# Turned sums of the SSM mixing moved into the projection ahead of it, and skip coefficients behind the first mixed half

## The chip, the core and the metric

The kernel runs on one core of a Trainium2 chip, in one launch. The core has TensorE (PE, matmuls into PSUM banks; PEld is its weight load), VectorE (DVE), ScalarE (ACT), GpSimd (POOL), and SyncE (SP), which here only issues DMAs from HBM into SBUF. Each engine works through its own program in order and waits on semaphores that the others raise. The metric is the device time of one execution in microseconds (us).

## The reference, cut to what matters

Two layers of a hybrid backbone over 512 tokens (256 of context, 256 of a latent grid) in four tiles of 128, width 1024. Each layer mixes tokens by retention, by a bidirectional state-space model (SSM) and by attention. The SSM part, per chunk of 128 tokens and per direction:

```
cum = jnp.cumsum(dtc * a, axis=2)
u = jnp.einsum('bcjgs,bcjgh,bcjghp->bcghps', bc, w_state, xdt)      # then a scan over the chunks
lmat = jnp.where(lower_tri, jnp.exp(jnp.where(lower_tri, seg, 0.0)), 0.0)   # seg = cum_i - cum_j
cb = jnp.einsum('bcigs,bcjgs->bcgij', cc, bc)
y = jnp.einsum('bcgij,bcghij,bcjghp->bcighp', cb, lmat, xdt)
y = y + jnp.einsum('bcigs,bcghps,bcigh->bcighp', cc, s_prev, jnp.exp(cum))
y = y + xc * d_skip[..., None]
```

Layer 0 needs all four tiles, layer 1 only the two latent ones (`X_TILES`) in the mixed output.

## The kernel before, in words

A layer is a row of stages, each a block in which all five engines have a program, with a barrier behind it. The change touches two stages that follow each other.

`ssm_project` multiplies the normed tokens by the weights of x, B, C (three column blocks n = 0, 1, 2, each of two weight units), convolves over time, and makes dt, `dta` = dt·a and their sums over the chunk. A weight unit is loaded by SP (`load_unit`), rounded by ACT (`split_hi`, L282), its rest made by POOL (`split_lo`, L290), and then used by three matmuls in place of one (`three`, L309 to L311).

`ssm_mix` first works on halves m = 0, 1, ...: one tile, one group of heads, four of its eight heads. Per half PE spreads differences of cumulative sums into two banks (L1187); ACT copies one bank (L1027) and makes four side factors (L1033); DVE takes the minimum with the other bank (`segments`, L1060); ACT exponentiates (L1037); DVE multiplies by C·B and by the side factor (`mix`, L1066, L1068); and three halves later PE multiplies by x (L1200). Layer 0 has 16 halves, layer 1 has 8. Then follows the recurrence over the chunks, 16 steps (L1125 to L1143 on DVE, L1212 and L1219 on PE). Ahead of the halves stand, in this order: on DVE the rows of dta (L1080), the skip sum, the differences of dt, the hi and lo parts of the turned sums (L1089 to L1092), the spread of two tiles (L1053), and C·B with the skip coefficients (L1098 to L1105); on PE the turning matmuls (L1167), the C·B products (L1172), and a part of the filler.

Two kinds of foreign work are threaded through the slots of this stage (slot m of the halves, then one per step). `Filler` projects the gate z in half pieces, 32 in layer 0 and 16 in layer 1, each of 12 matmuls; a list of weights tells how many fall into each slot, and `Z_HEAD` is the weight of slot 6, the head ahead of the halves: five half pieces in layer 0, three in layer 1. `fill.act(act, 6)` holds ACT's part of this head, the split of the second filler unit first. `modulation(slot)` multiplies the units of the modulation weights (`ada_rows`, L452), 24 in layer 0 and 16 in layer 1, the first in slot 1. SP loads for both, in one order written in the program:

```
fill.load(sp, 6)
for i in range(2):
    load_ada(sp, i)
```

`fill.load(sp, 6)` loads the fourth filler unit in two halves; `load_unit` has each wait for `lo_ready`, the split by POOL of a half of the second filler unit, whose place in the buffer it takes.

Of the kernel before, what the change touches and what calls it, by code (L numbers as in the profile page):

```python
# [22 lines left out]
P = 128  # L23
# [106 lines left out]
def program(nc, t):  # L130

    ctx = ExitStack()
    with ctx:
# [551 lines left out]

        def ssm_project(l, fill):
# [9 lines left out]
            dtT = at("dt_T", [SH, TOK], F32, outT_at + 16384)  # L696
            names = ("acc_set", "conv_done", "u_ready", "turned", "turned_out", "dt_copied", "dt_turned", "dt_act",
                     "dt_dve", "cum_sum", "cum_out", "exps_done", "dt_sum", "group_done")
            (acc_set, conv_done, u_ready, turned, turned_out, dt_copied, dt_turned, dt_act,
             dt_dve, cum_sum, cum_out, exps_done, dt_sum, group_done) = (stage_sem(s) for s in names)  # L700
# [14 lines left out]
            with nc.Block() as block:  # L715
# [64 lines left out]
                def _(dve):  # L780
# [41 lines left out]
                    ins.then_inc(dt_dve, 1)  # L822
                    dve.wait_ge(cum_sum, 1)
                    dve_step(dve, dve.tensor_copy(cums[:, :], ps[7][:, 256:512]))
                    dve.tensor_tensor(wst[:, :], cums[:, 128:256], cums[:, 0:128], ALU.subtract).then_inc(cum_out, 1)
                    conv(1)
                    dve.wait_ge(exps_done, 1)
# [9 lines left out]
                def _(pe):  # L837
                    def turn(i):

                        pe.wait_ge(u_ready, i + 1)  # L840
                        if i >= 2:
                            pe.wait_ge(turned_out, i - 1)
                        for tile in range(NT):
                            last = pe.transpose(ps[5 + i % 2][:, tile * P:(tile + 1) * P],
                                                u_of(i)[:, tile * P:(tile + 1) * P], ident)
                        last.then_inc(turned, 1)

                    norm.turn_first(pe)
                    for n in range(3):
                        if n == 2:  # L850
                            pe.wait_ge(conv_done, 4)
                        for u in range(2):
# [17 lines left out]
                            for k in range(4):  # L870
# [54 lines left out]
        Z_TAIL, Z_HEAD = [0, 0], [6, 6]  # L925
# [4 lines left out]
        def ssm_mix(l, tiles, ada_chunks, fill):  # L930
# [14 lines left out]
            delta = at("dt_delta", [P, 64], F32, work + 34304)  # L945
# [10 lines left out]
            cum_hi = at("cum_hi", [P, TOK], F32R, work + 45056)  # L956
            cum_part = at("cum_part", [P, TOK], F32R, work + 47104)
            cum_lhs = at("cum_lhs", [P, TOK], F32R, work + 49152)
            dta_rows = at("dta_rows", [P, TOK], F32, work + 49152)
            cum_row = at("cum_row", [P, TOK], F32, work + 45056)  # L960
            hp = heads[l]
# [8 lines left out]
            def by_head(a):  # L970
                return a.rearrange("p (h e) -> p h e", h=HG)

            names = ("skipped", "cum_turned", "lhs_ready", "spread_done", "seg_sum", "seg_out", "seg_exp", "mixed",
                     "intra", "intra_out", "weighted", "update", "update_out", "inter", "inter_out", "side_done", "backward", "rows_ready", "cb_sum", "coef_ready")
            (skipped, cum_turned, lhs_ready, spread_done, seg_sum, seg_out, seg_exp, mixed,
             intra, intra_out, weighted, update, update_out, inter, inter_out, side_done, backward, rows_ready, cb_sum, coef_ready) = (stage_sem(s) for s in names)
# [3 lines left out]
            lo_tok = tiles[0] * P  # L980
# [13 lines left out]
            with nc.Block() as block:  # L994
# [24 lines left out]
                def _(act):  # L1019
                    fill.act(act, 6)  # L1020
                    for m in range(slots):
                        if m < halves:
# [6 lines left out]
                            if m == 0:  # L1029
# [5 lines left out]
                            ins.then_inc(side_done, 1)  # L1035
                            act.wait_ge(seg_out, m + 1)
# [10 lines left out]
                def _(dve):  # L1047
# [29 lines left out]
                    for tile in tiles:  # L1077
                        for d in range(2):
                            c = tile * P + 64 * d
                            ins = dve.tensor_copy(dta_rows[:, c:c + 64].rearrange("p (g r h) -> p g r h", g=SG, r=4),  # L1080
                                                  dta[:, d * 64 + tile * SH:d * 64 + (tile + 1) * SH].rearrange(
                                                      "p (g h) -> p g h", g=SG).unsqueeze(2).to_broadcast([P, SG, 4, HG]))
                    ins.then_inc(rows_ready, 1)
                    dve_step(dve, dve.tensor_tensor(skip[:, :], hp[:, 72:88], hp[:, 88:104], ALU.add))
                    dve_step(dve, dve.tensor_tensor(delta[:, :], dtv[:, 0:64], dtv[:, 64:128], ALU.subtract))
                    dve.wait_ge(cum_turned, 1)
                    sel = const("row_sel")
                    c, a, b = ps[0][:, lo_tok:TOK], cum_part[:, lo_tok:TOK], cum_hi[:, lo_tok:TOK]
                    dve_step(dve, dve.tensor_copy(b, c))  # L1089
                    dve_step(dve, dve.scalar_tensor_tensor(a, b.bitcast(F32), sel[:, 0:1], c, ALU.mult, ALU.add))  # L1090
                    dve.tensor_scalar(cum_lhs[:, lo_tok:TOK], a.bitcast(F32), sel[:, 1:2], sel[:, 2:3], ALU.mult, ALU.add)
                    dve.tensor_scalar(cum_row[:, lo_tok:TOK], a.bitcast(F32), sel[:, 2:3], sel[:, 3:4], ALU.mult, ALU.add).then_inc(lhs_ready, 1)  # L1092
                    dve.wait_ge(lhs_ready, 1)
                    for tile in tiles[0:2]:
                        spread_rows(tile)
                    for i in range(len(jobs) // 4):
                        dve.wait_ge(cb_sum, i + 1)
                        dve_step(dve, dve.tensor_copy(cbs[i][:, :, :], ps[4 + i][:, :].rearrange("p (n i) -> p n i", n=4)))  # L1098
# [1862 lines left out]
```

## Time and profile before

| | |
|---|---|
| median of 3 runs | 2847.22 us (2845.05 to 2849.72) |
| the profiled execution | 2845.64 us |
| its span, first to last instruction | 2844.3 us |
| mean granted TensorE clock | 0.966 |
| PE busy | 2616.6 us, 92% |
| DVE, ACT, POOL busy | 1457.9, 1299.1, 762.5 us |
| HBM read | 493.37 MB, 174 GB/s over the span |

The SSM mixing of layer 0 lies at 139.7 to 281 us of the span, that of layer 1 begins at 1433.7. A busy time is no limit by itself: what counts is which engine waits for which at a given place. In a timeline row the bracket tells how long the engine stood idle before the row and which work ended last before it could go on. The granted clock is the share of TensorE's 2.4 GHz that it was given; 0.5 is the lower level of 1.2 GHz.

### The profile page before, as it was taken

How to read it: one execution, taken by the hardware profiler on the slowest of the kernel's cores; microseconds unless marked ns; L12 is line 12 of the kernel's file. 1: busy time of each engine (PE TensorE's matmuls, PEld its weight loads, DVE VectorE, ACT ScalarE, POOL GpSimd, SP SyncE). 2: the span in 40 equal slices, each digit the busy share in tenths (PEclk: the TensorE clock that was granted, in tenths of full speed). 3: DMA queues.
4: the chain of work that ended last, by engine and by line, in shares of the span. 5: the costliest groups of instructions: out<-in, count | busy, mean ns of one | idle time of the engine just before them, and what ended most of it. 6: DMA issues, size and time to landing. Idle time of an engine off the chain costs nothing. (4 is left out here: it accounts for less than half of the span.)

```text
span 2844.3 us, 34994 instructions
## 1 busy us (share of the span) xinstructions
PE 2616.6 (92%) x13281; PEld 2128.3 (75%) x13281; DVE 1457.9 (51%) x1709; ACT 1299.1 (46%) x1677; POOL 762.5 (27%) x346
## 2 busy tenths in 40 slices
PE   6998999999998799998988898887799999999997
PEld 4775778877777688877765787666688888888885
DVE  2476321433522422202465325443788888888886
ACT  2571423321442322223553334253577677777765
POOL 0330443234223244433323545534100000000000
PEclk9999999999999899999989999998799999999998
DMA  7275232123112233322264433412799999999997
GB/s 228 74 234 181 89 89 75 60 89 87 47 54 95 70 93 90 102 78 87 75 211 159 120 96 110 119 60 74 271 363 342 333 372 355 332 353 359 351 327 280
DMA packets 234571, 496.55 MB, mean 175 GB/s; under 512 B 14864, under 2 KB 111408, under 8 KB 234288
## 3 DMA queue, kind: packets, MB, share of 16 engines
q1 hardware_dynamic: 232544, 494.20, 51.1%
q8 instruction: 100, 1.64, 0.2%
q10 hardware_dynamic: 1872, 0.26, 0.1%
q14 instruction: 55, 0.45, 0.0%
HBM read 493.37 MB, written 1.05 MB: 174 GB/s over the span
## 5 line engine op out<-in xcount | busy, mean ns | idle before, releaser
L290 POOL TENSOR_TENSOR unit_lo<-raw_units,unit_hi 128x1024 fp32r<-128x1024 f32 x244 | 589.4, 2438 | 1087.0 <-ACT unit_hi L282 1087.0
L2639 DVE TENSOR_TENSOR moe_unit_lo<-moe_raw,moe_unit_hi 128x2048 fp32r<-128x2048 f32 (+1 forms) x283 | 612.0, 2175 | 103.5 <-ACT moe_unit_hi L2633 100.5
L2633 ACT ACTIVATE moe_unit_hi<-moe_raw 128x2048 fp32r<-128x2048 f32 (+1 forms) x280 | 509.1, 1821 | 218.9 <-PE bank L311 216.8
L282 ACT ACTIVATE unit_hi<-raw_units 128x1024 fp32r<-128x1024 f32 x246 | 246.6, 1052 | 508.3 <-PE bank L311 419.1
L309 PE MATMUL bank<-unit_hi,hT_hi 128*128 128x256 f32 (+1 forms) x1168 | 420.3, 360 | 32.1 <-PEq L1341 13.7
L310 PE MATMUL bank<-unit_lo,hT_hi 128*128 128x256 f32 (+1 forms) x1168 | 399.0, 342 | 0.0
L311 PE MATMUL bank<-unit_hi,hT_lo 128*128 128x256 f32 (+1 forms) x1168 | 398.6, 341 | 0.0
L309 PE MATMUL bank<-moe_unit_hi,xe_T_hi 128*128 128x512 f32 (+1 forms) x768 | 290.4, 378 | 1.1 <-DVE xe_T_lo L2670 1.1
L310 PE MATMUL bank<-moe_unit_lo,xe_T_hi 128*128 128x512 f32 (+1 forms) x768 | 287.0, 374 | 0.0
L311 PE MATMUL bank<-moe_unit_hi,xe_T_lo 128*128 128x512 f32 (+1 forms) x768 | 286.2, 373 | 0.0
L309 PEld LDWEIGHTS bank<-unit_hi,hT_hi 128*128 128x128 f32 x1168 | 225.6, 193 | 79.1 <-issue 42.7
L310 PEld LDWEIGHTS bank<-unit_lo,hT_hi 128*128 128x128 f32 x1168 | 225.9, 193 | 27.8 <-issue 4.1
L311 PEld LDWEIGHTS bank<-unit_hi,hT_lo 128*128 128x128 f32 x1168 | 225.3, 193 | 24.2
L309 PE MATMUL bank<-hT_hi,unit_hi 128*128 128x512 f32 (+1 forms) x544 | 214.7, 395 | 9.2 <-POOL unit_lo L2303 4.7
L310 PE MATMUL bank<-hT_lo,unit_hi 128*128 128x512 f32 (+1 forms) x544 | 212.4, 390 | 0.0
L311 PE MATMUL bank<-hT_hi,unit_lo 128*128 128x512 f32 (+1 forms) x544 | 212.1, 390 | 0.0
L2644 POOL COPY pick_column<-moe_route 128x4 f32 (+1 forms) x9 | 7.3, 813 | 711.4 <-PE bank L2860 695.0
L309 PE MATMUL bank<-unit_hi,outT_hi 128*128 128x512 f32 x384 | 153.7, 400 | 16.3 <-PEq L1273 3.5
L309 PEld LDWEIGHTS bank<-moe_unit_hi,xe_T_hi 128*128 128x128 f32 x768 | 145.1, 189 | 27.0 <-issue 1.3
L311 PEld LDWEIGHTS bank<-moe_unit_hi,xe_T_lo 128*128 128x128 f32 x768 | 144.8, 189 | 26.3
L310 PEld LDWEIGHTS bank<-moe_unit_lo,xe_T_hi 128*128 128x128 f32 x768 | 145.1, 189 | 25.0
L310 PE MATMUL bank<-unit_lo,outT_hi 128*128 128x512 f32 x384 | 152.3, 397 | 0.0
(401 smaller groups left out, 4175.9 us busy)
## 6 DMA issues: line engine op xcount, KB each, us to landing
moe_raw<-in_moe_w SPq DMA_DIRECT2D x224, 1024.0 KB, 7.4
raw_units<-in_w_in SPq DMA_DIRECT2D x160, 512.0 KB, 3.7
moe_raw<-in_moe_w SPq DMA_DIRECT2D x64, 768.0 KB, 4.3
ada_unit<-in_ada_w SPq DMA_DIRECT2D x40, 1024.0 KB, 5.2
raw_units<-in_ffn_w SPq DMA_DIRECT2D x66, 512.0 KB, 3.8
raw_units<-in_w_branch SPq DMA_DIRECT2D x48, 512.0 KB, 3.6
ada_first<-in_ada_w SPq DMA_DIRECT2D x8, 1024.0 KB, 13.7
raw_units<-in_w_out SPq DMA_DIRECT2D x16, 512.0 KB, 3.5
```

The lines of the kernel that those rows point to most:

```text
L282: act.activation(half_of(view(whi, g), half), half_of(view(raw, g), half), ACT.Copy).then_inc(hi_ready, 1)
L290: eng.tensor_tensor(lo, whole, hi.bitcast(F32), ALU.subtract).then_inc(lo_ready, 1)
L309: pe.matmul(out, a[0], w[0], start=first, stop=False)
L310: pe.matmul(out, a[0], w[1], start=False, stop=False)
L311: return pe.matmul(out, a[1], w[0], start=False, stop=last)
L2633: act.activation(moe_hi[:, at_unit % RING, 0:n], moe_raw[:, at_unit % SLOTS, 0:n], ACT.Copy).then_inc(hi_m, 1)
L2639: dve.tensor_tensor(moe_lo[:, at_unit % SLOTS, 0:n], moe_raw[:, at_unit % SLOTS, 0:n], moe_hi[:, at_unit % RING, 0:n].bitcast(F32), ALU.su ...
L2644: pool.tensor_copy(column[:, :, :], route[:, 0:2, :, bass.ds(nn, 1)].rearrange("p a j e -> p a (j e)")).then_inc(column_out, 1)
```

## The change

The turning moves. In `ssm_project` DVE now makes the rows of dta, the skip sum and the differences of dt right behind `dta`, PE turns them (`cum_turns`) in the middle of the first unit of n = 2, into bank 7 in place of bank 0, and DVE makes the hi and lo parts behind `conv(1)`. In `ssm_mix` only one tile is spread ahead of the first differences, PE's first pair of difference matmuls stands ahead of the filler head, the C·B products are only copied, and the skip coefficients are made in `skip_weights` behind the first mixed half. ACT's wait for them moves from half 0 to half 3, and `fill.act(act, 6)` from ahead of the loop to behind the side factors of half 0. `Z_HEAD` goes from 6 to 3: by the edges that `Filler` rounds, three half pieces stand in the head of layer 0 and two in that of layer 1, and the other 29 and 14 in the slots. SP's and POOL's programs keep their text.

```
 # ssm_project, DVE, behind dta
+                    dve.wait_ge(dt_dve, 3)
+                    for tile in q_tiles:
+                        for d in range(2):
...
+                    ins.then_inc(rows_ready, 1)
+                    dve.tensor_tensor(skip[:, :], hp[:, 72:88], hp[:, 88:104], ALU.add)
+                    dve.tensor_tensor(delta[:, :], dtv[:, 0:64], dtv[:, 64:128], ALU.subtract)
                     dve.wait_ge(cum_sum, 1)
...
                     conv(1)
+                    dve.wait_ge(cum_turned, 1)
...
+                    dve_step(dve, dve.tensor_copy(b, c))
+                    dve_step(dve, dve.scalar_tensor_tensor(a, b.bitcast(F32), sel[:, 0:1], c, ALU.mult, ALU.add))
+                    dve.tensor_scalar(cum_lhs[:, lo_tok:TOK], a.bitcast(F32), sel[:, 1:2], sel[:, 2:3], ALU.mult, ALU.add)
+                    dve.tensor_scalar(cum_row[:, lo_tok:TOK], a.bitcast(F32), sel[:, 2:3], sel[:, 3:4], ALU.mult, ALU.add)
 # ssm_project, PE
+                    def cum_turns():
+                        pe.wait_ge(rows_ready, 1)
+                        pe.wait_ge(cum_out, 1)
+                        for tile in q_tiles:
+                            for d, tri in enumerate(("tri_f", "tri_b")):
+                                turn_d = pe.matmul(ps[7][64 * d:64 * d + 64, tile * P:(tile + 1) * P],
...
+                        turn_d.then_inc(cum_turned, 1)
...
+                                if n == 2 and u == 0 and k == 1:
+                                    cum_turns()
...
-        Z_TAIL, Z_HEAD = [0, 0], [6, 6]
+        Z_TAIL, Z_HEAD = [0, 0], [3, 3]
 # ssm_mix, ACT
-                    fill.act(act, 6)
...
-                            if m == 0:
+                            if m == 3:
                                 act.wait_ge(coef_ready, 1)
...
                             ins.then_inc(side_done, 1)
+                            if m == 0:
+                                fill.act(act, 6)
                             act.wait_ge(seg_out, m + 1)
 # ssm_mix, DVE
+                    def skip_weights():
+                        for i in range(len(jobs) // 4):
...
+                    spread_rows(tiles[0])
                     for i in range(len(jobs) // 4):
                         dve.wait_ge(cb_sum, i + 1)
...
+                        dve.tensor_copy(cbs[i][:, :, :], ps[4 + i][:, :].rearrange("p (n i) -> p n i", n=4)).then_inc(cb_out, 1)
+                    dve.wait_ge(cb_out, len(jobs) // 4)
                     segments(0)
+                    spread_rows(tiles[1])
...
                         mix(m)
+                        if m == 0:
+                            skip_weights()
 # ssm_mix, PE
-                    pe.wait_ge(rows_ready, 1)
-                    for tile in tiles:
...
-                    fill.pe(pe, 6)
-                    pe.wait_ge(lhs_ready, 1)
-                    pe.wait_ge(coef_ready, 1)
...
                             last.then_inc(seg_sum, 1)
+                        if m == 0:
+                            fill.pe(pe, 6)
+                            pe.wait_ge(cb_out, len(jobs) // 4)
                         modulation(m)
```

ACT at the opening of the mixing stage of layer 0, before and after (L282 rounds the two halves of the second filler unit, L375 takes a finished filler piece; in the kernel after, the copy, the side factors and the exponential are L1059, L1065 and L1071):

```order
L282 ACTIVATE unit_hi<-raw_units 128x1024 [waits unit_used,raw_loaded1_0]
L282 ACTIVATE unit_hi<-raw_units 128x1024 [waits raw_loaded1_1]
L375 ACTIVATE xres<-bank 128x256 [waits zf0_fill_done] x2
L1027 ACTIVATE segments<-bank 128x512 [waits seg_sum_2]
L1033 ACTIVATE dt_side<-constants,ssm_dt,dt_delta 128x128 [waits coef_ready_2]
L1033 ACTIVATE dt_side<-constants,ssm_dt,dt_delta 128x128 x3
L1037 ACT_TABLE_LOAD
L1037 ACTIVATE segments<-segments 128x512 [waits seg_out_2]
```

```order
L1059 ACTIVATE segments<-bank 128x512 [waits seg_sum_2]
L1065 ACTIVATE dt_side<-constants,ssm_dt,dt_delta 128x128 x4
L282 ACTIVATE unit_hi<-raw_units 128x1024 [waits unit_used,raw_loaded1_0]
L282 ACTIVATE unit_hi<-raw_units 128x1024 [waits raw_loaded1_1]
L375 ACTIVATE xres<-bank 128x256 [waits zf0_fill_done]
L1071 ACT_TABLE_LOAD
L1071 ACTIVATE segments<-segments 128x512 [waits seg_out_2]
```

The split of the second filler unit stood first and now stands behind a copy that waits for PE's first pair of difference matmuls, and behind four side factors.

SP at the same place in the kernel after (it reads the same in the kernel before, with L992 for L1025):

```order
L273 DMA raw_units<-in_w_in 128x4x256 [waits lo_ready] x2
L1025 DMA ada_unit_1197<-in_ada_w 128x8x256
L1025 DMA ada_unit_1198<-in_ada_w 128x8x256
L1025 DMA ada_unit_1197<-in_ada_w 128x8x256 [waits ada_used_2]
L1025 DMA ada_unit_1198<-in_ada_w 128x8x256 [waits ada_used_2]
```

Nothing moved here: two filler loads that wait for POOL stand ahead of the first two modulation loads.

PE at the same place, before and then after (L1189 and L1201 are the C·B products and the difference matmuls of the kernel after):

```order
L1167 MATMUL bank<-constants,dta_rows 64x128 [waits rows_ready_2]
L1167 MATMUL bank<-constants,dta_rows 64x128 x7
L1172 MATMUL bank<-C_T,B_T 128x128 x8
L309 MATMUL bank<-unit_hi,hT_hi 128x256 [waits lo_ready]
L310 MATMUL bank<-unit_lo,hT_hi 128x256
```

```order
L1189 MATMUL bank<-C_T,B_T 128x128 x8
L1201 MATMUL bank<-cum_spread,cum_lhs 128x512 [waits spread_done_2]
L1201 MATMUL bank<-cum_spread,cum_lhs 128x512
L309 MATMUL bank<-unit_hi,hT_hi 128x256 [waits lo_ready]
L310 MATMUL bank<-unit_lo,hT_hi 128x256
```

The turning has left the stage, and the first pair of difference matmuls now stands ahead of the filler head instead of behind it.

## Rows read from the trace of the kernel before

**Rows 1.** The page: busy time of each engine, share of the span.

```profile
PE 2616.6 (92%) x13281; PEld 2128.3 (75%) x13281; DVE 1457.9 (51%) x1709; ACT 1299.1 (46%) x1677; POOL 762.5 (27%) x346
```

**Rows 2.** Stretches: length, busy PE PEld DVE ACT POOL, granted clock, DMA.

```profile
142.60:146.40 3.80, 3.80 (x20) 3.80 (x19) 3.51 (x5) 0.00 (x0) 2.96 (x2) 0.52 0.52 142
146.40:153.50 7.10, 7.10 (x60) 6.95 (x58) 6.80 (x10) 0.77 (x2) 0.00 (x0) 1.00 1.00 309
172.00:218.00 46.00, 44.34 (x416) 35.58 (x415) 32.10 (x43) 32.73 (x76) 13.71 (x8) 1.00 0.79 254
218.00:281.00 63.00, 55.91 (x382) 32.91 (x381) 41.09 (x57) 5.14 (x11) 5.13 (x2) 0.95 0.55 183
1446.00:1452.00 6.00, 5.03 (x29) 3.33 (x30) 2.47 (x4) 5.97 (x13) 1.79 (x2) 0.50 0.70 218
```

**Rows 3.** Timeline, layer 0's mixing stage: start, duration, engine, work, [idle before].

```profile
139.76 2.00 ACT L282 ACTIVATE unit_hi<-raw_units 128x1024 fp32r<-128x1024 f32 x2 [0.34 <-PEq L715]
...
140.69 1.98 PE L1167 MATMUL bank<-constants,dta_rows 128*64 128x128 f32 x16 [3.88 <-DVE dta_rows L1080]
...
142.59 3.77 PE L1172 MATMUL bank<-C_T,B_T 128*128 128x128 f32 x16
...
146.33 2.36 DVE L1053 TENSOR_TENSOR cum_spread<-cum_row,constants 128x1024 fp32r<-128x1024 f32 x2
...
153.54 0.50 PE L1187 MATMUL bank<-cum_spread,cum_lhs 32*128 32x512 f32 x2
...
154.08 0.60 ACT L1027 ACTIVATE segments<-bank 128x512 f32<-128x512 f32 x1 [1.53 <-PE bank L1187]
154.57 1.64 ACT L1033 ACTIVATE dt_side<-constants,ssm_dt,dt_delta 128x128 f32<-128x128 f32 x4
...
155.88 1.42 PE L452 MATMUL bank<-ada_unit,cond 128*32 128x256 f32 x16
...
160.03 0.50 PE L1187 MATMUL bank<-cum_spread,cum_lhs 32*128 32x512 f32 x2
```

**Rows 4.** SP's DMA issues at that place, and landings of L992, 139 to 157.

```profile
143.27 2.69 SPq L273 DMA_DIRECT2D raw_units<-in_w_in  x2
146.01 1.12 SPq L992 DMA_DIRECT2D ada_unit<-in_ada_w  x2
...
DMA to landing us min/median/max: 7.1/8.3/9.5
```

**Rows 5.** Timeline and landings of L992 at the opening of layer 1's mixing stage.

```profile
1433.69 2.00 ACT L282 ACTIVATE unit_hi<-raw_units 128x1024 fp32r<-128x1024 f32 x2 [0.51 <-PEq L715]
...
1434.20 0.66 PE L1167 MATMUL bank<-constants,dta_rows 128*64 128x128 f32 x8 [2.68 <-DVE dta_rows L1080]
1434.79 1.16 PE L1172 MATMUL bank<-C_T,B_T 128*128 128x128 f32 x8
...
1444.76 0.80 PE L1187 MATMUL bank<-cum_spread,cum_lhs 32*128 32x512 f32 x2 [4.50 <-DVE skip_coef L1105]
...
1447.69 1.94 PE L452 MATMUL bank<-ada_unit,cond 128*32 128x256 f32 x16
...
1452.41 0.79 PE L1187 MATMUL bank<-cum_spread,cum_lhs 32*128 32x512 f32 x2
...
1440.05 17.65 SPq L992 DMA_DIRECT2D ada_unit<-in_ada_w  x4
...
DMA to landing us min/median/max: 5.1/6.9/9.3
```

**Rows 6.** Timeline, POOL, DVE and PE in layer 0's recurrence.

```profile
239.03 5.13 POOL L290 TENSOR_TENSOR unit_lo<-raw_units,unit_hi 128x1024 fp32r<-128x1024 f32 x2 [24.61 <-ACT unit_hi L282]
...
239.21 2.75 DVE L1133 TENSOR_TENSOR y_ssm<-y_ssm,y_part 128x512 f32<-128x512 f32 x1
...
254.19 0.69 DVE L1133 TENSOR_TENSOR y_ssm<-y_ssm,y_part 128x512 f32<-128x512 f32 x1
...
246.08 2.08 PE L1219 MATMUL bank<-x_weighted,B_tok 128*128 128x512 f32 x2 [4.49 <-DVE x_weighted L1125]
```

More of the change, by code:

```diff
@@ L684, in ready, with cum_tensors @@
                 pe.wait_ge(self.parts, d + 1)
+        def cum_tensors():
+            cum_hi = at("cum_hi", [P, TOK], F32R, work + 45056)
+            cum_part = at("cum_part", [P, TOK], F32R, work + 47104)
+            cum_lhs = at("cum_lhs", [P, TOK], F32R, work + 49152)
+            dta_rows = at("dta_rows", [P, TOK], F32, work + 49152)
+            cum_row = at("cum_row", [P, TOK], F32, work + 45056)
+            delta = at("dt_delta", [P, 64], F32, work + 34304)
+            return cum_hi, cum_part, cum_lhs, dta_rows, cum_row, delta
         def ssm_project(l, fill):
@@ L696, in ssm_project @@
             dtT = at("dt_T", [SH, TOK], F32, outT_at + 16384)
+            cum_hi, cum_part, cum_lhs, dta_rows, cum_row, delta = cum_tensors()
             names = ("acc_set", "conv_done", "u_ready", "turned", "turned_out", "dt_copied", "dt_turned", "dt_act",
-                     "dt_dve", "cum_sum", "cum_out", "exps_done", "dt_sum", "group_done")
+                     "dt_dve", "cum_sum", "cum_out", "exps_done", "dt_sum", "group_done", "rows_ready", "cum_turned")
             (acc_set, conv_done, u_ready, turned, turned_out, dt_copied, dt_turned, dt_act,
-             dt_dve, cum_sum, cum_out, exps_done, dt_sum, group_done) = (stage_sem(s) for s in names)
+             dt_dve, cum_sum, cum_out, exps_done, dt_sum, group_done, rows_ready, cum_turned) = (stage_sem(s) for s in names)
+            q_tiles = ALL_TILES if l == 0 else X_TILES
+            lo_tok = q_tiles[0] * P
             cw, cb, hp = col(l, "conv_w"), col(l, "conv_b"), heads[l]
@@ L944, in ssm_mix @@
             dtv, dta, tmp1, cums, exps, ecum, wst, dec, skip = decay_tensors()
-            delta = at("dt_delta", [P, 64], F32, work + 34304)
+            cum_lhs, cum_row, delta = cum_tensors()[2], cum_tensors()[4], cum_tensors()[5]
             coef = at("skip_coef", [P, 64], F32, work + 34560)
@@ L971, in by_head @@
                 return a.rearrange("p (h e) -> p h e", h=HG)
[L973 to L976, printed above, removed]
+            names = ("skipped", "spread_done", "seg_sum", "seg_out", "seg_exp", "mixed",
+                     "intra", "intra_out", "weighted", "update", "update_out", "inter", "inter_out", "side_done", "backward", "cb_sum", "cb_out", "coef_ready")
+            (skipped, spread_done, seg_sum, seg_out, seg_exp, mixed,
+             intra, intra_out, weighted, update, update_out, inter, inter_out, side_done, backward, cb_sum, cb_out, coef_ready) = (stage_sem(s) for s in names)
             jobs = [(tile, g) for tile in tiles for g in range(SG)]
@@ L1090, in _ @@
[L1090 to L1095, printed above, removed]
+                    def skip_weights():
+                        for i in range(len(jobs) // 4):
+                            dve_step(dve, dve.tensor_tensor(junk[:, :, :], cbs[i][:, :, :], ident.unsqueeze(1).to_broadcast([P, 4, P]), ALU.mult))
+                            dve_step(dve, dve.tensor_reduce(cbd[:, 4 * i:4 * i + 4], junk[:, :, :], AX.X, ALU.add))
+                        w, n = slice(64 + tiles[0] * SH, 128), len(jobs)
+                        dve_step(dve, dve.tensor_tensor(coef[:, 0:HG * n].rearrange("p (n h) -> p n h", h=HG),
+                                                        dtv[:, w].rearrange("p (n h) -> p n h", h=HG), spread(cbd[:, 0:n], n, HG), ALU.mult))
+                        c = coef[:, 0:HG * n].rearrange("p (t h) -> p t h", h=SH)
+                        dve.tensor_tensor(c, c, skip[:, :].unsqueeze(1).to_broadcast([P, len(tiles), SH]), ALU.add).then_inc(coef_ready, 1)
```

39 lines of the change are left out of this document (7 added, 32 removed).

## The prediction

> **What bounds the kernel now.** I read the page's busy times first: TensorE (PE) is busy 92% of the span [rows 1], so what counts is when PE waits and how much it has to do. The change touches only the SSM projection and the SSM mixing, once per layer, so I went to the timeline around the start of each mixing stage, then to the DMA queue that SyncE (SP) feeds, then to the busy times by stretch. In layer 0 the stage opens at 139.7: VectorE (DVE) builds the rows of dta, PE turns them in 1.98 us and makes the eight C·B products in 3.77, then five half pieces of the filler projection (60 matmuls in 7.10 us, 0.12 each, 1.44 per half piece of 12) cover DVE's work until the first pair of difference matmuls (L1187) at 153.54 [rows 2, 3]. So PE's own cover ends there just as DVE is ready. In layer 1 the cover is only three half pieces, and PE stands 4.50 us before L1187, waiting for the skip coefficients [rows 5]. Later PE is the bound in layer 0: 44.34 of 46 us busy from 172 to 218, then 55.91 of 63 in the recurrence [rows 2]. There, work added to PE costs nearly its length and a late start is not made up.
>
> The head has a second chain that PE hardly feels today. Slot 1 of PE's loop multiplies the first unit of the modulation weights (L452, `ada_rows`), at 155.88 and at 1447.69. That unit is loaded by SP, and in SP's program the two loads of a filler unit stand ahead of it, which wait for GpSimd (POOL) to have split the second filler unit, which waits for ScalarE (ACT) to have rounded it. In the trace this runs: ACT's split starts at 139.76, the first thing ACT does in the stage; SP issues the second filler half and then the modulation load at 146.01, 6.25 us after the split's start; the two modulation loads of this stretch land 7.1 and 9.5 us after issue [rows 3, 4]. I give the first issue the 7.1: landed at 153.1, 2.8 before PE asks. In layer 1: split 1433.69, issue 1440.05 (6.36 later); with 6.9 of the three landings there it lands at 1447.0, 0.7 before PE asks [rows 5]. So the slack of this chain is 2.8 and 0.7 us.
>
> **The change part by part.** *Moved into the projection:* eight matmuls of dta (layer 1: four). At layer 1's rate, 0.66 for four, they take 1.3 and 0.66 us [rows 5]; layer 0's 1.98 for eight came after an idle of 3.88, and the stretch behind it was granted 0.52, the 1.2 GHz level [rows 2, 3]. PE is continuously busy there, so both lie on the path; I take 1.3 for layer 0 and 0.3 to 0.7 for layer 1. The vector work moved with them lies in gaps of DVE behind its own PE waits, and I cost it at nothing. The stage then opens at 141.0 and about 1434.2.
>
> *Removed from the head:* PE's wait for dta, the turning, DVE's four row operations, one of the two spreads and the skip coefficients. What is left ahead of the first pair: one spread on DVE (1.2, half of the 2.36 for two [rows 3]) beside the C·B products. These take 2.3 us at layer 1's 1.16 for four, or 3.77 as they did in layer 0 at the lower level [rows 3, 5]. PE is idle about 3.0 us before them now, nearer to layer 1's 2.68, after which a product took 0.29, than to layer 0's 3.88, after which one took 0.47; so I take 2.3 and keep 3.77 for the range. First pair at 143.4 (to 144.9) instead of 153.54, and in layer 1 at 1435.5 instead of 1444.76. That is the gain on offer: some 10 and 9 us.
>
> *Where it stops.* On ACT the call `fill.act(act, 6)` moves from ahead of the loop to behind the side factors of the first half. Every instruction that it issues moves, the split of the second filler unit among them, and with it POOL's split, SP's two filler loads and SP's modulation loads, which stay behind these in SP's order. From the first pair to the start of ACT's copy is 0.54 us, and copy plus side factors take 2.13 (154.08 to 156.21) [rows 3]. The split so starts at 143.4 + 0.54 + 2.13 = 146.1 in layer 0 (147.8 at the slow end: pair at 144.9 and, as in layer 1, 0.3 longer, 0.80 against 0.50 [rows 3, 5]), and at about 1438.2 in layer 1. Then the chain of before: issue 6.25 later at 152.3, landed 7.1 later at 159.4 (slow end 161.2); layer 1: 1438.2 + 6.36 + 6.9 = 1451.5. PE reaches its first `ada_rows` long before that: three half pieces after the pair, 4.3 us, so near 149; in layer 1 near 1439.5. It waits some 10 and 12 us. All behind it in PE's queue waits too: the filler piece of slot 1 and the difference matmuls of every later half, so ACT and DVE run dry. The first `ada_rows` comes 159.4 − 155.88 = 3.5 us later than before (to 5.3), and 1451.5 − 1447.69 = 3.8 later in layer 1.
>
> *After the wait.* From `ada_rows` to the next pair of L1187 took 160.03 − 155.88 = 4.15 in layer 0, and 1452.41 − 1447.69 = 4.72 in layer 1, where 16 rows of it took 1.94 against 1.42 [rows 3, 5]. Layer 1's came after the 4.50 of idling and was granted 0.50 (1.2 GHz) [rows 2, 5]; PE now idles longer before both, so I take 4.72 for both: 0.6 more in layer 0, nothing new in layer 1.
> The page "TensorE: Matmul & The Clock Gate" of the Trainium skill (section "HAM oscillation") says that a PE which waits long for a DMA comes back throttled, and that this is paid at every such wait. By that rule the change costs this term in both layers, as summed; were the clock kept at 2.4 GHz, the unit and the filler piece would take about half of the 4.72, and the total would be some 2 us less per layer.
>
> *Filler.* The head has three half pieces instead of five in layer 0, two instead of three in layer 1. Two times 1.44 = 2.9 us and once 1.44 go into later slots. In layer 0 these are full, but a few waits of PE stand there (1.7 us up to 218, 7.1 behind), so I take 2.0 of 2.9 with ends 1.0 and 2.9; in layer 1 the piece is made up in the recurrence: 0.5, ends 0 and 1.4. The skip coefficients now fall into PE's wait, and ACT asks for them only at the fourth half: nothing, while that wait covers them; without it they would stand between the first and the second mixed half on DVE.
>
> Sum: layer 0: 3.5 + 0.6 + 2.0 = 6.1 (5.1 to 8.8); layer 1: 3.8 + 0.5 = 4.3 (3.6 to 5.3). The projection's 1.6 to 2.0 is inside, since the stage's opening was taken as later. Together +10.4 us (8.7 to 14.1; with landings of 9.5 and 9.3 for the first issue up to 18.9).
>
> **The rivals.** *The head's gain arrives.* If the first modulation load were not late (SP's loads free of the split, or landing by 149 and 1439.5), PE would start slot 1 at 148.7 instead of 155.88, −7.2, give back the 2.9 of filler, and gain about 7 in layer 1: −11, 2834.6. It decides at a landing before about 149 and 1440; for that the split would have to start 10 to 12 us earlier, before the stage opens. Against it stands the order on SP, unchanged by the diff, and the 6.25 and 6.36 us from split to issue in both layers. For it: nothing in the trace, only that I may have misread which wait holds SP. Chance 0.10.
>
> *A collision in the recurrence goes away.* Filler splits of POOL run beside DVE. At 239.03 one did, and a DVE addition that began at 239.21 took 2.75 us, four times the 0.69 of its like; PE waited 4.49 for DVE [rows 6]. With the new plan of slots this split comes a slot later, at another DVE operation. If it misses, 4.5 comes back: +5.9, 2851.5. It may as well fall on a worse place, +3.
> The page "SBUF — State Buffer" (section "Who interferes with whom") of the Trainium skill says that a vector operation with two SBUF inputs and a GpSimd operation exclude each other for a whole instruction, whichever starts first. By that rule the 4.5 us hang on the order of starts, and the rival has its chance; the trace agrees with its 2.75 us. Chance 0.15.
>
> *Wash:* the waits cancel the gain to within the bound below, 2843 to 2851. It needs the first landing some 3 us sooner in each layer than I have it. Chance 0.07.
>
> **How the numbers follow.** The profiled execution took 2845.64 us, 1.6 below the median of three, 2847.22. 2845.64 + 10.4 = 2856.0, which I give; the forecast's own range is 2852 to 2864.5. Its chance is 0.68. About 0.2% (5.7 us) is what a measurement of this kernel can tell from no change. Slower by more than that: the forecast and a little of the collision case, 0.70. Within it: most of the collision case and the wash, 0.20. Faster: 0.10. The range leaves out the gain and little else: 2844 to 2864.
>
> **What would show it.** In the profile after, in both layers: PE's first L452 row carries an idle of some 10 us released by the DMA of `ada_unit`; ACT's second-unit split (L282) stands behind the first side factors, and SP's first modulation issue some 6.3 us behind it; the first pair of differences is about 10 us earlier, the second adjoining pair after `ada_rows` some 4 later than before. Wrong would be: the modulation issue at the stage's opening, no DMA wait at L452, or a recurrence that starts no later than 218.

## The result, and the profile after

| | before | after |
|---|---|---|
| median | 2848.15 us (8 runs, 2845.05 to 2851.84) | 2866.09 us (8 runs, 2857.92 to 2870.68) |
| the profiled execution, its span | 2845.64, 2844.3 | 2866.34, 2865.0 |
| mean granted TensorE clock | 0.966 | 0.962 |

The ratio is 1.0058, with the interval 1.0046 to 1.0071: the change made the kernel slower by some 16.5 us. The forecast, 2856.0 with a range of 2844 to 2864, had the direction right and lies 10 us too low. Of these, 2.5 come from its starting point, the profiled execution of 2845.64, which lies below the median of 2848.15; the others come from the change itself, put at 10.4 us.

Layer 0 of the kernel after, timeline rows of all engines (start, length, engine, line, operation; the bracket is the idle time ahead and what ended it):

```profile
141.30 2.02 PE L1189 MATMUL bank<-C_T,B_T 128*128 128x128 f32 x16 [2.92 <-PEq L727]
143.26 0.50 PE L1201 MATMUL bank<-cum_spread,cum_lhs 32*128 32x512 f32 x2
...
145.83 1.99 ACT L282 ACTIVATE unit_hi<-raw_units 128x1024 fp32r<-128x1024 f32 x2
...
152.10 1.13 SPq L1025 DMA_DIRECT2D ada_unit<-in_ada_w  x2
...
159.27 1.94 PE L452 MATMUL bank<-ada_unit,cond 128*32 128x256 f32 x16 [10.60 <-DMA ada_unit<-in_ada_w]
...
163.88 0.50 PE L1201 MATMUL bank<-cum_spread,cum_lhs 32*128 32x512 f32 x2
...
226.74 1.12 PE L1236 MATMUL bank<-x_weighted,B_tok 128*128 128x512 f32 x2 [0.45 <-DVE x_weighted L1148]
...
247.88 5.09 POOL L290 TENSOR_TENSOR unit_lo<-raw_units,unit_hi 128x1024 fp32r<-128x1024 f32 x2 [24.80 <-ACT unit_hi L282]
248.05 2.72 DVE L1156 TENSOR_TENSOR y_ssm<-y_ssm,y_part 128x512 f32<-128x512 f32 x1
250.69 2.82 DVE L1161 TENSOR_TENSOR ssm_state<-ssm_state,ssm_decay 128x512 f32<-128x512 f32 x1
...
254.90 2.08 PE L1236 MATMUL bank<-x_weighted,B_tok 128*128 128x512 f32 x2 [5.89 <-DVE x_weighted L1148]
...
291.44 0.47 PE L309 MATMUL bank<-unit_hi,hT_hi 128*128 128x512 f32 x1 [1.43 <-PEq L1027]
```

The head runs as forecast. The first pair of differences comes 10.3 us earlier than in [rows 3] (143.26 against 153.54), ACT's split only behind the side factors at 145.83, SP's first modulation load at 152.10, and PE stands 10.60 us for it. The third pair (163.88) is 3.85 us later than before (160.03). Three rows mark what the prediction sized too small: the first step of the recurrence at 226.74, the gate (the stage behind the mixing) at 291.44, and the collision of POOL and DVE in between, with a wait of 5.89 where [rows 6] has 4.49.

Layer 1 of the kernel after, from the opening of the mixing to the gate:

```profile
1445.14 1.13 PE L1189 MATMUL bank<-C_T,B_T 128*128 128x128 f32 x8 [2.12 <-PEq L727]
...
1455.24 1.13 SPq L1025 DMA_DIRECT2D ada_unit<-in_ada_w  x2
...
1462.00 1.93 PE L452 MATMUL bank<-ada_unit,cond 128*32 128x256 f32 x16 [10.10 <-DMA ada_unit<-in_ada_w]
...
1466.72 0.79 PE L1201 MATMUL bank<-cum_spread,cum_lhs 32*128 32x512 f32 x2
...
1497.04 1.12 PE L1236 MATMUL bank<-x_weighted,B_tok 128*128 128x512 f32 x2
...
1500.91 5.11 POOL L290 TENSOR_TENSOR unit_lo<-raw_units,unit_hi 128x1024 fp32r<-128x1024 f32 x2 [15.93 <-ACT unit_hi L282]
1502.30 1.51 DVE L1148 TENSOR_TENSOR x_weighted<-x_tok,ssm_w_state 128x512 f32<-128x512 f32 x1
1503.86 1.13 PE L1236 MATMUL bank<-x_weighted,B_tok 128*128 128x512 f32 x2 [2.21 <-DVE x_weighted L1148]
...
1522.64 5.09 POOL L290 TENSOR_TENSOR unit_lo<-raw_units,unit_hi 128x1024 fp32r<-128x1024 f32 x2 [16.62 <-ACT unit_hi L282]
1522.77 2.76 DVE L1148 TENSOR_TENSOR x_weighted<-x_tok,ssm_w_state 128x512 f32<-128x512 f32 x1
1525.45 0.68 DVE L1154 TENSOR_TENSOR y_part<-bank,ssm_ecum 128x512 f32<-128x512 f32 x1
1525.59 2.08 PE L1236 MATMUL bank<-x_weighted,B_tok 128*128 128x512 f32 x2 [2.67 <-DVE x_weighted L1148]
...
1551.97 0.47 PE L309 MATMUL bank<-unit_hi,hT_hi 128*128 128x512 f32 x1 [1.43 <-PEq L1027]
```

The same places in the kernel before, which the prediction did not use: the first step of the recurrence and the gate of each layer, and the one collision in layer 1's recurrence.

```profile
219.64 1.13 PE L1219 MATMUL bank<-x_weighted,B_tok 128*128 128x512 f32 x2 [0.45 <-DVE x_weighted L1125]
...
281.85 0.47 PE L309 MATMUL bank<-unit_hi,hT_hi 128*128 128x512 f32 x1 [1.43 <-PEq L994]
...
1482.63 1.12 PE L1219 MATMUL bank<-x_weighted,B_tok 128*128 128x512 f32 x2
...
1503.84 5.14 POOL L290 TENSOR_TENSOR unit_lo<-raw_units,unit_hi 128x1024 fp32r<-128x1024 f32 x2 [19.05 <-ACT unit_hi L282]
1504.38 2.38 DVE L1125 TENSOR_TENSOR x_weighted<-x_tok,ssm_w_state 128x512 f32<-128x512 f32 x1
...
1531.62 0.47 PE L309 MATMUL bank<-unit_hi,hT_hi 128*128 128x512 f32 x1 [1.90 <-PEq L994]
```

From these rows and [rows 3, 5] the 20.7 us between the two spans fall out by stretch ("third pair" is the first pair of L1187, now L1201, behind the first `ada_rows`; layer 1 counts from its opening, here PE's first matmul of the stage, 1434.20 and 1445.14). The two profiled executions lie some 3 to 4 us further apart than the medians (17.9) and the ratio (16.5), so a row holds for these two executions:

| stretch | before | after | more | forecast |
|---|---|---|---|---|
| start to third pair, layer 0 | 160.03 | 163.88 | 3.85 | 3.5 + 0.6 |
| on to the recurrence | 59.61 | 62.86 | 3.25 | 2.0 for this and the next |
| recurrence, layer 0 | 62.21 | 64.70 | 2.49 | |
| gate of layer 0 to the opening in layer 1 | 1152.35 | 1153.70 | 1.35 | 0 |
| opening to third pair, layer 1 | 18.21 | 21.58 | 3.37 | 3.8, projection included |
| on to the recurrence | 30.22 | 30.32 | 0.10 | 0.5 for this and the next |
| recurrence, layer 1 | 48.99 | 54.93 | 5.94 | |
| gate of layer 1 to the end | | | 0.35 | 0 |

The heads hold to within half a us. Of the excess of 10.3 us, 9.3 stand in the rows where the prediction had only the filler's length: 5.74 against 2.0 in layer 0, 6.04 against 0.5 in layer 1.

### The profile page after: what moved, and what is told of

Read it like the earlier page. It is cut to its first block and busy times, and to the rows that moved or that the text cites. A ratio compares the mean times of both kernels' runs of the same rounds, so it can differ in the third digit from the quotient of the medians.

```text
span 2865.0 us, 34993 instructions
## 1 busy us (share of the span) xinstructions
PE 2621.5 (91%) x13281; PEld 2129.9 (74%) x13281; DVE 1462.0 (51%) x1709; ACT 1298.9 (45%) x1677; POOL 761.5 (27%) x346
## 5 line engine op out<-in xcount | busy, mean ns | idle before, releaser
L282 ACT ACTIVATE unit_hi<-raw_units 128x1024 fp32r<-128x1024 f32 x246 | 246.6, 1052 | 511.1 <-PE bank L311 422.1
L309 PE MATMUL bank<-unit_hi,hT_hi 128*128 128x256 f32 (+1 forms) x1168 | 422.6, 362 | 33.6 <-PEq L1358 13.7
L311 PE MATMUL bank<-unit_hi,outT_lo 128*128 128x512 f32 x384 | 151.5, 395 | 0.0
## 6 DMA issues: line engine op xcount, KB each, us to landing
ada_first<-in_ada_w SPq DMA_DIRECT2D x8, 1024.0 KB, 13.7
```

What stands on the lines that cost most here:

```text
L282: act.activation(half_of(view(whi, g), half), half_of(view(raw, g), half), ACT.Copy).then_inc(hi_ready, 1)
L309: pe.matmul(out, a[0], w[0], start=first, stop=False)
L311: return pe.matmul(out, a[1], w[0], start=False, stop=last)
```

## The experiments

Ratios are to the kernel before, run beside each on the same chip. **The theory** after this reading: two causes. The modulation load is late because its issue stands behind the moved split, and the new plan of slots (Z_HEAD 3) moves the splits of filler units in the recurrences, where POOL and DVE collide. **The rivals**: that something other than the split holds SP; that the recurrences lose because of the late load ahead of them; that the filler costs by its length or its loads alone.

**Late load: take it away, or shorten it.** Two edits of the changed kernel. In the first, SP issues the modulation loads first:

```
-                    fill.load(sp, 6)
                     for i in range(2):
                         load_ada(sp, i)
+                    fill.load(sp, 6)
```

> The changed kernel with one edit: SP issues its first two modulation loads ahead of the two filler loads. If the late modulation load is the cause of the loss in both heads, PE's waits of 10.6 us (layer 0) and 10.1 us (layer 1) ahead of the first ada_rows go, slot 1 starts near 148.7 in layer 0 instead of 159.3, and the time falls by some 20 us from 2866 to about 2846, and lower, to about 2838, if layer 1's slower recurrence was also a consequence of that wait. If something else held PE there, or if the recurrences make up any start, the time stays within 3 us of 2866.

In the second, only ACT's split goes back to the stage's opening:

```
...
+                    split_hi(act, fill.a0 + 1, fill.b0)
                     for m in range(slots):
...
-                                fill.act(act, 6)
+                                fill.act(act, 6, split=False)
```

> The changed kernel with one edit: ACT's split of the second filler unit stands again at the opening of the stage, the rest of ACT's filler part stays behind the side factors. If the chain split, POOL, SP's filler load, SP's modulation load sets the wait, the chain starts some 4.6 us earlier in each layer (141.2 instead of 145.8), the load lands at 154.6, the waits fall from 10.6 and 10.1 to about 6 and 5.5, and the time falls by about 9 us to 2857. If the wait is set by the load's own DMA time or by another queue, it does not move: 2866.

Measured: 2849.76 us with the loads first, ratio to the kernel before 1.0010 (0.9999 to 1.0022); 2859.29 with the split first, 1.0040 (1.0026 to 1.0055). So the late load costs 0.48%, some 13.7 us, less than the 20 expected. A chain that starts some 4 us earlier takes back somewhat more than a third of it, though the interval overlaps with the changed kernel's (1.0046 to 1.0071); the waits show it more plainly. With the split first, PE's two waits were 4.67 and 7.39 instead of 10.60 and 10.10. The second is longer than the 5.5 expected: the split started only 3.8 us earlier there, and POOL took 5.70 us instead of 4.69 for its part. That the split's place sets the load's time is shown from both sides, and the recurrences do not follow the load: with the loads first they keep their waits. Timeline rows of the kernel with the loads first:

```profile
141.50 1.32 SPq L1025 DMA_DIRECT2D ada_unit<-in_ada_w  x2
...
148.72 1.07 PE L452 MATMUL bank<-ada_unit,cond 128*32 128x256 f32 x16
...
156.46 0.50 PE L1201 MATMUL bank<-cum_spread,cum_lhs 32*128 32x512 f32 x2 [2.00 <-DVE segments L1094]
...
248.35 2.07 PE L1236 MATMUL bank<-x_weighted,B_tok 128*128 128x512 f32 x2 [5.88 <-DVE x_weighted L1148]
```

The first unit is multiplied at 148.72, without a wait and at a granted clock of 1.00 (148.72 to 151.35). But now the skip coefficients (six DVE instructions, 152.44 to 155.80) stand between the first and the second mixed half, and PE waits 2.00 for the segments behind them; in layer 1 it waits 3.57 there. The prediction had named this as the cost once the cover is gone. The fourth pair still comes 6.6 us earlier than the 163.09 of before; the first step of the recurrence comes at 220.55, later than the 219.64 of before. The head's lead is used up on the way, 64.1 us from the fourth pair to the recurrence against 56.5, in slots that are full.

**The plan of slots: undo it, and make it alone.** The changed kernel with Z_HEAD 6, and the kernel before with Z_HEAD 3:

```
-        Z_TAIL, Z_HEAD = [0, 0], [3, 3]
+        Z_TAIL, Z_HEAD = [0, 0], [6, 6]
```

> The changed kernel with Z_HEAD back at 6, so five half pieces in the head of layer 0 and three in layer 1, as in the kernel before. All of the added ones fall into PE's wait for the modulation load. If the filler that the change put into the slots costs its length where PE is full, layer 0 gains 2.9 us; if the plan of slots is also what put a second unit split into layer 1's recurrence (5.9 us longer than before) and a later split at its end (1.5 us), layer 1 gains up to 7 more: 2856 to 2860. If the filler was free in the slots, and the recurrence is slower for another reason, the time stays at 2866.

> The kernel before with one edit: Z_HEAD 3, the filler plan of the change alone. DVE still sets the first pair at 153.5, so the shorter head gives nothing, and if the plan costs what the changed kernel's traces show, layer 0 loses 2.9 us in the halves and 2.5 in the recurrence, layer 1 some 1.4, 5.9 and 1.5 at its end: about 2859. If the plan was only bad together with the late load, 2847.

Measured: 2857.22 (1.0035, 1.0023 to 1.0047) for the changed kernel without its plan, 2861.6 (1.0044, 1.0031 to 1.0058) for the plan alone. So the plan alone costs some 12.5 us, on a kernel that has none of the change's other parts and no late load. A part of the 12.5 is lost cover in the heads: with fewer half pieces there PE stands 4.01 us before the first pair in layer 0 and 5.9 in layer 1, where it stood 4.50 [rows 5]. The waits in the recurrences, of the kernel before with Z_HEAD 3, are those of the changed kernel again, to 0.01 us (the third, at 1497.10, is 2.22):

```profile
251.30 2.08 PE L1219 MATMUL bank<-x_weighted,B_tok 128*128 128x512 f32 x2 [5.90 <-DVE x_weighted L1125]
...
1518.81 1.96 PE L1219 MATMUL bank<-x_weighted,B_tok 128*128 128x512 f32 x2 [2.67 <-DVE x_weighted L1125]
```

**ACT's move and SP's order, each alone on the kernel before.** `fill.act(act, 6)` behind the side factors of half 0, and SP's modulation loads first:

> The kernel before with one edit: ACT's filler part behind the side factors of the first half, as in the change. If the chain split, POOL, SP, modulation load decides, the split starts near 156.2 and 1447.6, the load is issued 6.3 later and lands some 7 after that, near 169.6 and 1461: PE waits about 13 us in each layer, and the time is about 2870, above the changed kernel. If the order on ACT matters little, 2847.

> The kernel before with one edit: modulation loads first on SP. The load had 2.8 and 0.7 us of slack there, so an earlier one gives nothing by itself: 2847, within 3. If the order on SP helps on its own, for instance by quieter DMA queues later, it would be lower by more than that.

Measured: 2870.87 (1.0082, 1.0056 to 1.0108) and 2845.30 (0.9990, 0.9977 to 1.0003). ACT's move alone is worse than the whole change, because in the kernel before the first half comes later and the split with it. Rows of that kernel:

```profile
154.57 1.99 ACT L282 ACTIVATE unit_hi<-raw_units 128x1024 fp32r<-128x1024 f32 x2
...
167.16 1.94 PE L452 MATMUL bank<-ada_unit,cond 128*32 128x256 f32 x16 [12.77 <-DMA ada_unit<-in_ada_w]
...
1465.59 1.93 PE L452 MATMUL bank<-ada_unit,cond 128*32 128x256 f32 x16 [12.57 <-DMA ada_unit<-in_ada_w]
```

SP's order alone gives nothing that the interval can tell, as a slack of 2.8 and 0.7 us says.

**Both edits: the best version.** The changed kernel with the loads first and Z_HEAD 6:

> The changed kernel with both edits: modulation loads first on SP, and Z_HEAD back at 6. Apart they gave 2849.8 and 2857.2 against 2866.1 (gains of 16.3 and 8.9). If the two causes are independent and add, 2841. But with the modulation load on time no wait covers the two half pieces (2.9 us) in layer 0's head and the one (1.4) in layer 1's, so of the 8.9 some 4.6 are left, the recurrences' part: 2845, just below the kernel before. If the second edit only filled the wait, nothing is left: 2850.

Measured: 2842.27, ratio 0.9975 (0.9962 to 0.9989), some 7 us faster than the kernel before; the two edits add in full. By the ratios their sum, 0.48% and 0.23%, would make 0.9987, inside the interval; the 4.3 us of filler that were expected to be paid for again do not show. The head in layer 0 shows why it is not more:

```profile
144.56 0.79 PE L1201 MATMUL bank<-cum_spread,cum_lhs 32*128 32x512 f32 x2
...
153.37 0.49 PE L1201 MATMUL bank<-cum_spread,cum_lhs 32*128 32x512 f32 x2
...
160.85 0.49 PE L1201 MATMUL bank<-cum_spread,cum_lhs 32*128 32x512 f32 x2 [1.31 <-DVE segments L1094]
```

The second pair of the kernel before:

```profile
155.45 0.50 PE L1187 MATMUL bank<-cum_spread,cum_lhs 32*128 32x512 f32 x2 [1.41 <-DVE segments L1060]
```

The first pair leads by 9.0 us, the second (153.37 against 155.45) by 2.1, since between them lie the same five half pieces that stood ahead of the first pair. What was to be won in layer 0 was PE's idle time there, not the distance of the first pair. From the first work of the stage to the gate layer 0 takes 142.0 us in this kernel (140.88 to 282.90) and 142.1 before (139.76 to 281.85); layer 1, where PE stood 4.50 us [rows 5], takes 93.6 (1431.76 to 1525.33) against 97.9 (1433.69 to 1531.62). The rest of the gain between the two profiles, 3.0 us, lies in the stages from layer 0's gate to layer 1's mixing, 1148.9 us against 1151.8, of which the change touches only layer 1's projection; they took 1150.6 to 1153.7 in three profiles of the changed kernel, so this part can't be shown to be the work of the edits.

**Which layer.** The loads first, Z_HEAD 6 in layer 0 and 3 in layer 1:

> The changed kernel with modulation loads first on SP, Z_HEAD 6 in layer 0 and 3 in layer 1, so the plan of the change in layer 1 alone. By the stretches of the trace layer 1 carries about 7 of the 10 us (5.9 in the recurrence, 1.5 at the gate behind it) and layer 0 some 3: 0.9975 of the kernel before plus 7 us, about 2849. If the two layers share it evenly, 2847; if layer 0 carries it, 2844.

Measured: 2848.34, ratio 0.9999 (0.9986 to 1.0012). Between 0.9975 (both at 6) and 1.0010 (both at 3) layer 1 alone makes 0.24 of the 0.35%, some 7 of 10 us. Each of these ratios is known to some 0.13%, so the 0.11% left for layer 0 are not clear of noise.

**The collisions themselves.** POOL's split shortened in the slots of the recurrences, on the kernels with the loads first (the split's remainder is left out beyond 32 columns of each row block):

```
...
-                        fill.lo(pool, 7 + slot)
+                        fill.lo(pool, 7 + slot, 2048 if slot < halves + 3 else 32)
```

> The changed kernel with modulation loads first on SP, and POOL's split of a filler unit in the slots of the recurrence done on 32 columns only (the rest of the remainder keeps old values): it leaves that work out, to see what POOL costs beside DVE there. The same without the shortening gave 1.001 of the kernel before. If POOL's splits colliding with DVE are what the plan of slots costs in the recurrences, PE's waits of 5.88 us in layer 0 and 2.21 and 2.67 in layer 1 go, with some 3 us at the lower clock behind them: 14 us less, about 2836, and the plan with Z_HEAD 6 shortened in the same way comes out within 4 us of it. If it is the length of the filler or the load of its weights, no more than 2 us are won, and the two stay 10 us apart.

> The same with Z_HEAD 6 (0.9975 of the kernel before without the shortening). By the collisions PE's wait of 4.49 us in layer 0 goes and perhaps 1 to 3 us in layer 1, where it waited 1.16 and 1.72: 5 to 8 us less, about 2835, and the gap between the two plans closes from 10 us to 4 or less. By the filler's length the gap stays.

Measured: 2835.57 (0.9953, 0.9936 to 0.9969) with Z_HEAD 3, 2833.33 (0.9937, 0.9920 to 0.9953) with 6. Against their like with whole splits that is 0.57% and 0.38% less, 16 and 11 us, so POOL's splits cost under either plan. The two plans now lie 0.16% apart (4.5 us, by the medians 2.2) instead of 0.35%; each ratio is known to some 0.15%, so the times alone do not show that the gap closes. Rows of the shortened kernel with Z_HEAD 3:

```profile
238.54 0.69 DVE L1157 TENSOR_TENSOR y_ssm<-y_ssm,y_part 128x512 f32<-128x512 f32 x1
...
241.21 1.12 PE L1237 MATMUL bank<-x_weighted,B_tok 128*128 128x512 f32 x2 [1.72 <-DVE x_weighted L1149]
```

The same step of the shortened kernel with Z_HEAD 6:

```profile
239.91 1.13 PE L1237 MATMUL bank<-x_weighted,B_tok 128*128 128x512 f32 x2 [0.28 <-DVE x_weighted L1149]
```

The recurrences of layer 0 and layer 1 in the busy times by stretch (stretch, length, busy PE PEld DVE ACT POOL, granted clock, DMA), with whole splits, Z_HEAD 3 and then 6:

```profile
220.50:285.30 64.80, 55.82 (x377) 33.76 (x377) 40.30 (x56) 5.69 (x13) 5.09 (x2) 0.95 0.51 170
1484.60:1538.00 53.40, 45.24 (x294) 25.15 (x293) 35.05 (x48) 6.68 (x13) 10.20 (x4) 0.94 0.57 191
```

```profile
221.13:282.90 61.77, 54.41 (x364) 32.16 (x365) 40.33 (x55) 5.17 (x12) 5.13 (x2) 0.94 0.54 178
1476.34:1525.33 48.99, 40.77 (x281) 22.11 (x281) 33.80 (x48) 4.51 (x10) 7.30 (x3) 1.00 0.62 208
```

The same with shortened splits, Z_HEAD 3 and then 6:

```profile
217.40:275.70 58.30, 53.34 (x376) 32.62 (x377) 36.11 (x55) 5.65 (x13) 1.03 (x2) 1.00 0.57 189
1469.80:1517.90 48.10, 42.09 (x293) 23.53 (x293) 30.54 (x47) 6.66 (x13) 1.56 (x4) 1.00 0.64 214
```

```profile
217.73:272.92 55.19, 51.98 (x364) 31.17 (x365) 36.12 (x55) 5.16 (x12) 1.03 (x2) 1.00 0.60 200
1470.17:1516.80 46.63, 40.51 (x281) 22.18 (x281) 30.50 (x47) 4.50 (x10) 0.79 (x2) 1.00 0.66 219
```

With Z_HEAD 3 DVE's addition is back at 0.69 and PE's wait falls from 5.88 to 1.72. Each recurrence loses 5 to 6.5 us, together 11.8 of the 16, DVE's busy time some 4.3 in each, and the granted clock is 1.00 throughout: a part of the collision's price is PE's lower clock behind the wait. PE does the same work in both, so the filler's length is not what was saved.

What the plan of slots costs is another matter, and the collisions are only a part of it. In layer 0 the two plans lie 3.0 us apart with whole splits and 3.1 with shortened ones. The collision costs PE 4.2 us of waiting under either plan (5.88 to 1.72, and 4.49 to 0.28). What differs is the filler: some 12 matmuls more in the recurrence (1.4 us), and none in the step of the collision, which held a half piece before, so that PE waits 1.4 us longer there. In layer 1 the plans lie 4.4 us apart with whole splits and 1.5 with shortened ones. The 1.5 are about the length of the 12 matmuls more. The other 2.9 go with the splits (by one profile of each kernel), and they are not idle time of PE, which is 8.2 us under both plans, but its clock, 0.94 against 1.00.

**The changed kernel again, twice,** since its executions lie apart by more than those of before:

> The changed kernel once more, unedited, for a second profile: its executions lie at 2858 in two of eight and at 2865 to 2871 in six. If the difference is made by stretches at the lower granted clock (1.2 GHz) behind PE's waits, which do not fall alike in every execution, a profile near 2858 shows the same waits (10.6 and 10.1 us at the heads, 5.9, 2.2 and 2.7 in the recurrences) and a higher mean granted clock than 0.962. If it is made by the collisions, one of those waits is missing there.

> The same as the run before it, a third profile of the unedited changed kernel: same waits and another clock if the granted clock makes the difference between its executions, a missing wait if the collisions make it.

Measured: 2868.32 and 2863.18. All three profiles have the same waits (9.78 to 10.60 at the head of layer 0, 10.10 to 10.51 in layer 1, 5.89 to 5.90, 2.21 to 2.22 and 2.67). The clock differs: from layer 1's third pair to its recurrence the first of the two ran 33.0 us at 0.84, the second 30.3 at 0.93.

```profile
1465.50:1498.50 33.00, 29.20 (x237) 22.62 (x236) 18.53 (x25) 18.40 (x41) 5.12 (x2) 0.84 0.67 220
```

```profile
1463.60:1493.90 30.30, 26.50 (x237) 20.13 (x236) 18.54 (x25) 18.40 (x41) 5.13 (x2) 0.93 0.72 237
```

No profile fell on one of the two executions at 2858, so what these lack stays open.

## Why the prediction was right or wrong

- **What bounds the kernel, and the order on SP: right.** The modulation load behind the filler's loads, these behind POOL's split, that behind ACT's: forecast issue 152.3, measured 152.10; forecast `ada_rows` 159.4 with an idle of some 10, measured 159.27 with 10.60. Moving SP's two loads alone took the wait away.
- **The projection's part: right.** The stage opened at 141.30, forecast 141.0, with C·B at 2.02 us (forecast 2.3). How near this came is in part luck: the nine other profiles of the same projection opened it at 139.70 to 141.87, with C·B at up to 3.75.
- **After the wait: right.** 16 rows took 1.94 and 1.93 in the two heads, both at a granted clock of 0.50 (159.27 to 163.70, 1462.00 to 1466.70), and the third pair came 3.85 late where 4.1 was summed. With the load on time the same rows took 1.07 in layer 0. The Trainium skill, "TensorE: Matmul & The Clock Gate", section "HAM oscillation", says that a PE which waits long for a DMA comes back throttled; both long waits agree.
- **The term "Filler": mis-sized, and this is where the prediction failed.** It priced half pieces by their length, 2.0 and 0.5 us, took the one of layer 1 for made up in the recurrence, and left the place of the splits to a rival with a chance of 0.15 and, on its bad side, a price of 3 us in layer 0 alone. By experiment the plan costs 10 us with the load on time (1.0010 against 0.9975), 12.5 alone, and 6.5 where the late load covers a part of it (1.0058 against 1.0035). Some 7 of the 10 lie in layer 1, where the prediction had looked at no row of the recurrence at all: there the third unit's split moves into the recurrence's second step and stretches an `x_weighted` to 1.51; PE waits 2.21 us for it, of which 1.38 stay with the split shortened, so the larger part is a step without filler. The fourth's split stretches an `x_weighted` to 2.76, and PE waits 2.67, of which 0.65 stay with the split shortened. Yet PE's idle time in this recurrence is 8.2 us before and after. What grew is its busy time, from 40.77 to 46.74: by some 12 matmuls, a half piece, and by a granted clock of 0.91 instead of 1.00. The same idle time comes in longer single waits (before, the longest was 1.72), and the clock falls behind them; that the length of a wait is what lowers it is argued from this order and from the shortened splits, where both go. This is no accident of one execution: the five profiles with Z_HEAD 6 in layer 1 and whole splits have 1.00 in this recurrence, the seven with Z_HEAD 3 have 0.91 to 0.94. In layer 0 the wait at the collision grows from 4.49 to 5.89 by the length of the half piece that the step has lost; the two DVE operations that the split meets are the same as before and take as long (2.72 and 2.82 us, before 2.75 and 2.82). The 3.25 us in the halves of layer 0 go with some 11 matmuls more and a granted clock of 0.97 instead of 1.00, behind waits of 1.04 and 0.81 that the kernel before does not have there; no run takes them apart.

The recurrence of layer 1 in the busy times by stretch, in the kernel before and then after (the granted clock is the third number from the right):

```profile
1482.63:1531.62 48.99, 40.77 (x280) 22.11 (x281) 33.80 (x47) 4.50 (x10) 7.30 (x3) 1.00 0.63 208
```

```profile
1497.04:1551.97 54.93, 46.74 (x293) 26.27 (x293) 35.06 (x47) 6.67 (x13) 10.21 (x4) 0.91 0.56 186
```

- **The rival "a collision goes away": the mechanism right, but the gain did not come.** No split that was moved within the recurrences missed DVE. To be a rival it needed the places of all splits in both recurrences, which the plan's numbers and the order of DVE's steps would have told.
- **The rival "the head's gain arrives": priced too high.** It was put at −11, 2834.6. With the load on time the kernel came to 2849.76, and with the old plan of slots to 2842.27, −7. The distance of the first pair (10 us) was taken for a gain; in layer 0 PE's cover had hidden it, as the prediction's own first part says.
- **The range** reached 2864 and the median lies 2.1 above it. It came that close by luck: its upper end was made of landings of 9.5 and 9.3 us for the first loads, and these came after 7.2 and 6.8 (152.10 to 159.27, 1455.24 to 1462.00). What was missing was the price of the new places of half pieces and splits in both layers as a bound of the filler term.

## What to carry to other kernels

Whoever moves a call that issues work for several engines should follow it to the last queue that waits for it: here an ACT split moved by 6 us put a transfer with 2.8 us of slack 10 us behind its user. And a plan that spreads foreign work over slots is not priced by the length of the work alone: list which steps lose the work that filled PE's wait, in which step each instruction of POOL will start, and which two-input DVE instructions of the critical chain stand there. A first instruction that comes 10 us earlier gains only the idle time of the bounding engine.

## What the runs showed of the hardware

- In the rows of the recurrences a POOL subtraction held DVE only where both of DVE's inputs lie in SBUF. At 1522.77 a product of two SBUF tensors took 2.76 us beside POOL's split, and at 1525.45, with the split still running, a product with a PSUM bank took 0.68. POOL itself was slowed little: its two halves took 5.09 to 5.14 in the recurrences and 4.70 at the head of layer 0. The Trainium skill, "SBUF — State Buffer", section "Who interferes with whom", says that a DVE instruction with two SBUF inputs contends with a GpSimd instruction that reads SBUF; the rows agree.
- A wait of PE for DVE of only 1 to 3 us was in several places followed by a stretch that lay in part at the lower level: a granted clock of 0.75 from 160 to 170 us in the kernel with the loads first, behind the wait of 2.00 that ended at 156.46. The same waits did not always bring it: the last two profiles of the changed kernel have them alike and ran the same stretch at 0.84 and 0.93. When such a wait does this stays open.

```profile
160.00:170.00 10.00, 10.00 (x78) 7.28 (x78) 8.62 (x9) 6.03 (x15) 5.63 (x4) 0.75 0.47 141
```
